# Where the convolution and the recurrence stand: a share of their steps beside the second half's projections, the others between the attention units

### What is the reference?

```python
def conformer_conv_mixer(a_val, a_gate, w, b, ln_g, ln_b):
    u = a_val * jax.nn.sigmoid(a_gate)
    u = causal_dwconv(u, w, b)
    u = layer_norm(u, ln_g, ln_b)
    return jax.nn.silu(u)

def rg_lru(x, w_a, b_a, w_i, b_i, lam):
    B, S, C = x.shape
    xh = x.reshape(B, S, LRU_HEADS, C // LRU_HEADS)
    r = jax.nn.sigmoid(jnp.einsum('bshi,hij->bshj', xh, w_a).reshape(B, S, C) + b_a)
    i = jax.nn.sigmoid(jnp.einsum('bshi,hij->bshj', xh, w_i).reshape(B, S, C) + b_i)
    log_a = -LRU_C * r.astype(jnp.float32) * jax.nn.softplus(-lam.astype(jnp.float32))
    a = jnp.exp(log_a)
    bterm = jnp.sqrt(-jnp.expm1(2.0 * log_a)) * (i * x).astype(jnp.float32)

    def combine(e1, e2):
        a1, b1 = e1
        a2, b2 = e2
        return a1 * a2, a2 * b1 + b2

    _, h = lax.associative_scan(combine, (a, bterm), axis=1)
    return h.astype(x.dtype)

def griffin_recurrent_mixer(b_x, b_gate, cw, cb, w_a, b_a, w_i, b_i, lam):
    u = causal_dwconv(b_x, cw, cb)
    h = rg_lru(u, w_a, b_a, w_i, b_i, lam)
    return h * jax.nn.gelu(b_gate)

...
              g_ffn_pre, w_up, ffn_conv_w, ffn_conv_b, w_down, g_ffn_post):
    cos, sin = rope_tables(x.shape[1], HEAD_DIM)
    for l in range(DEPTH):
        h = rms_norm(x, g_mix_pre[l])
        a_val, a_gate, b_x, b_gate, q, k, v = jnp.split(h @ w_in[l], IN_SPLITS, axis=-1)
        y_a = conformer_conv_mixer(a_val, a_gate, conv_w[l], conv_b[l], conv_ln_g[l], conv_ln_b[l])
        y_b = griffin_recurrent_mixer(b_x, b_gate, lru_conv_w[l], lru_conv_b[l], lru_w_a[l],
                                      lru_b_a[l], lru_w_i[l], lru_b_i[l], lru_lambda[l])
        y_c = dilated_attention_mixer(q, k, v, cos, sin)
        y = jnp.concatenate([y_a, y_b, y_c], axis=-1) @ w_out[l]
        x = x + rms_norm(y, g_mix_post[l])
        h = rms_norm(x, g_mem_pre[l])
        mem_n = rms_norm(mem, g_mem_kv[l])
        y = memory_cross_attn(h, mem_n, w_mem_q[l], w_mem_kv[l], w_mem_o[l])
        x = x + rms_norm(y, g_mem_post[l])
        h = rms_norm(x, g_ffn_pre[l])
        u = causal_dwconv(h @ w_up[l], ffn_conv_w[l], ffn_conv_b[l])
        gt, up = jnp.split(u, 2, axis=-1)
        y = (jax.nn.gelu(gt) * up) @ w_down[l]
        x = x + rms_norm(y, g_ffn_post[l])
    return x
```

### What does the change do?

All 85 steps remain. Steps 0 to 34 run behind the slots 5 to 39 of the second half's 40 projection tiles, one per slot, on each of the three engines; steps 35 to 84 are spread over the 80 units, 5 steps on 8 units. Banks 6 and 7 are held for the steps, so the second half's projections go round six banks. The recurrence's rounds take both channel groups of the first half before the second half; the carry gets a column for each channel group. The diagonal matrices are made in ten parts rather than eight, starting at the first slot. A staging buffer and the Sigmoid's buffer get places of their own in the on-chip memory. In the diff, functions that only moved are left out.

```diff
@@ -374,35 +374,51 @@
 
 
 
-    GROUPS = [(g, tq) for g in range(2) for tq in range(2)]
+    def slots(h):
+
+        some = []
+        for g in range(2):
+            some += [("b_x", g, 2 * h + tq, 4 + g) for tq in range(2)] + [("b_gate", g, 2 * h + tq, 6 + g) for tq in range(2)]
+            for tq in range(2):
+                some += [("rope", (g, j), 2 * h + tq, 8 + 4 * g + j) for j in range(4)]
+                some += [("v", 8 * h + 4 * g + 2 * tq + j, 2 * h + tq, None) for j in range(2)]
+        for ch in range(2):
+            for tq in range(2):
+                some += [("a_gate", ch, 2 * h + tq, 2 + ch), ("a_val", ch, 2 * h + tq, ch)]
+        return some
+
+
+
+    STEPS_FROM, STEPS, LATE = 5, 85, 35
+
+    def steps_project(n):
+        return [n - STEPS_FROM] if n >= STEPS_FROM else []
+
+    def steps_mix(t):
+
+        at = [LATE + (STEPS - LATE) * i // 80 for i in (t, t + 1)]
+        return range(at[0], at[1]) if t < 80 else []
 
     def pe_project(pe, weave, l, h):
         if l == 0 and h == 0:
             run(pe_stat_x(pe, (l, "mix_pre", 0)))
         if h == 0:
             weave.add(pe_stat_x(pe, (l, "mix_pre", 1)), 4)
-        for i, (g, tq) in enumerate(GROUPS):
-            if tq == 0:
-                pe_tiles(pe, l, h, (("b_x", g, 4 + g), ("b_gate", g, 6 + g)))
-            tb = 2 * h + tq
-            for j in range(4):
-                pe_proj(pe, ("rope", l, g, tb, j // 2, j % 2), ("in", l, h, 8 + 4 * g + j), h_rhs(tb), h_events(l, "mix_pre", tb), used=tq == 1)
-            for j in range(2):
-                pe_v(pe, l, 8 * h + 2 * i + j)
+        else:
+            bk.held.update({6: "steps", 7: "steps"})
+        for n, (name, i, tb, w) in enumerate(slots(h)):
+            if name == "v":
+                pe_v(pe, l, i)
+            else:
+                tile = ("rope", l, i[0], tb, i[1] // 2, i[1] % 2) if name == "rope" else (name, l, i, tb)
+                pe_proj(pe, tile, ("in", l, h, w), h_rhs(tb), h_events(l, "mix_pre", tb), used=tb % 2 == 1)
+            if h:
+                for k in steps_project(n):
+                    pe_beside(pe, l, k)
+            elif name in ("v", "a_gate", "a_val"):
                 weave.tick()
-        for ch in range(2):
-            for tq in range(2):
-                for name, w in (("a_gate", 2 + ch), ("a_val", ch)):
-                    tb = 2 * h + tq
-                    pe_proj(pe, (name, l, ch, tb), ("in", l, h, w), h_rhs(tb), h_events(l, "mix_pre", tb), used=tq == 1)
-                    weave.tick()
         weave.finish()
-
-    def pe_tiles(pe, l, h, some):
-        for name, ch, w in some:
-            for tq in range(2):
-                tb = 2 * h + tq
-                pe_proj(pe, (name, l, ch, tb), ("in", l, h, w), h_rhs(tb), h_events(l, "mix_pre", tb), used=tq == 1)
+        bk.close_tile("steps")
 
...
@@ -420,53 +436,63 @@
             run(act_pre(act, (l, "mix_pre", 0)))
         if h == 0:
             weave.add(act_pre(act, (l, "mix_pre", 1)), 2)
-        for i in range(8):
...
-            weave.tick()
+        else:
+            act_lambda(act, l)
+        for n, (name, i, tb, _) in enumerate(slots(h)):
+            if h and n < 10:
+                act_diag(act, l, n)
+            if name == "b_x":
+                act_b_x(act, l, i, tb)
+            elif name == "b_gate":
+                act_b_gate(act, l, i, tb)
+            elif name == "v":
+                act_v(act, l, i)
+            elif name == "a_gate":
+                act_a_gate(act, l, i, tb)
             if h:
-                act_diag(act, l, i)
-        for ch in range(2):
-            for tq in range(2):
-                tb = 2 * h + tq
-                tile = ("a_gate", l, ch, tb)
-                before = [("glu", l, *glu_at(4 * h + 2 * ch + tq - 2))] if 4 * h + 2 * ch + tq >= 2 else []
-                for w in bk.due("act", ("full", tile), *stored(l, 0), *before):
-                    act.wait_ge(*w)
-                act.activation(out=SGT[:, tq, :], in_=ps[bk.bank(tile)], func=AF.Sigmoid).then_inc(
-                    *bk.hit("glu_s", ("glu_s", l, ch, tb), ("emptied", tile)))
+                for k in steps_project(n):
+                    act_beside(act, l, k)
+            elif name in ("v", "a_gate"):
                 weave.tick()
         weave.finish()
 
...
+    def act_a_gate(act, l, ch, tb):
+        tile = ("a_gate", l, ch, tb)
+        n = 4 * (tb // 2) + 2 * ch + tb % 2
+        before = [("glu", l, *glu_at(n - 2))] if n >= 2 else [("y_used", l - 1, "ffn_post", 1, 7)] if l else []
+        for w in bk.due("act", ("full", tile), *before):
+            act.wait_ge(*w)
+        act.activation(out=SGT[:, tb % 2, :], in_=ps[bk.bank(tile)], func=AF.Sigmoid).then_inc(
+            *bk.hit("glu_s", ("glu_s", l, ch, tb), ("emptied", tile)))
...
     def act_diag(act, l, part):
 
         if part == 0:
             for w in bk.due("act", ("ident", l), ("par",), ("h", l, "mix_pre", 7, 1), *stored(l, 1)):
                 act.wait_ge(*w)
-        for n in range(8 * part, min(8 * part + 8, 62)):
+        for n in range(7 * part, min(7 * part + 7, 62)):
             ins = act.activation(out=DGS[:, n // 31, n % 31, :], in_=IDENT, func=AF.Identity, scale=par(l, "conv_w", n))
             if n % 31 == 30:
                 ins.then_inc(*bk.hit("diag", ("diag", l, n // 31)))
...
@@ -484,24 +510,27 @@
             run(dve_pre(dve, (l, "mix_pre", 0)))
         elif h == 0:
             weave.add(dve_post(dve, (l - 1, "ffn_post", 1), yf))
-        for i, (g, tq) in enumerate(GROUPS):
-            for qk in range(2):
-                dve_rope(dve, l, h, g, tq, qk)
+        else:
+            dve_lambda(dve, l)
+        for n, (name, i, tb, _) in enumerate(slots(h)):
+            if name == "rope" and i[1] % 2:
+                dve_rope(dve, l, h, i[0], tb % 2, i[1] // 2)
                 weave.tick()
-        weave.finish()
-        if h == 0:
-            for w in bk.due("dve", *stored(l, 0), *moved(l, 0)):
-                dve.wait_ge(*w)
...
+            if h == 0 and n == 32:
+                weave.finish()
+                for w in bk.due("dve", *stored(l, 0), *moved(l, 0)):
                     dve.wait_ge(*w)
-                dve.tensor_tensor(out=UPB[:, ch, 32 + tb * TB:32 + (tb + 1) * TB], in0=ps[bk.bank(tile)], in1=SGT[:, tq, :],
-                                  op=ALU.mult).then_inc(*bk.hit("glu", ("glu", l, ch, tb), ("emptied", tile)))
+                dve.memset(UPB[:, :, 0:32], 0.0).then_inc(*bk.hit("glu", ("upad", l)))
+                dve.memset(BX[:, :, 0:4], 0.0).then_inc(*bk.hit("glu", ("bpad", l)))
+            if name == "a_val":
...
+            if h:
+                for k in steps_project(n):
+                    dve_beside(dve, l, k)
...
@@ -691,7 +719,8 @@
                 pe_scores(pe, l, t)
             if 2 <= t < NU + 2:
                 pe_values(pe, l, t - 2)
-            pe_beside(pe, l, t)
+            for k in steps_mix(t):
+                pe_beside(pe, l, k)
...
@@ -716,7 +745,7 @@
 
     def it_at(it):
 
-        return it // 2, it % 2
+        return it % 2, it // 2
...
-            for w in bk.due("dve", ("biu", l, it), *([("carry", l, it - 1)] if hf else [])):
+            for w in bk.due("dve", ("biu", l, it), *([("carry", l, it - 2)] if hf else [])):
                 dve.wait_ge(*w)
-            dve.tensor_tensor_scan(out=T1, data0=T2, data1=T3, initial=CST[:, 16:17] if hf else 0.0, op0=ALU.mult, op1=ALU.add).then_inc(
+            dve.tensor_tensor_scan(out=T1, data0=T2, data1=T3, initial=CST[:, 16 + ch:17 + ch] if hf else 0.0, op0=ALU.mult, op1=ALU.add).then_inc(
...
@@ -1482,13 +1511,9 @@
 
     o = put("UPB", [128, 2, 32 + S], BF16, xa)
     o = put("BX", [128, 2, 4 + S], F32, o)
-    put("SGT", [128, 2, TB], F32, o)
     o = put("AC0", [128, 2, TB], F32, o)
     put("UB", [128, HT], BF16, o)
-    t["STG"] = []
-    for h in range(2):
-        put("STG%d" % h, [128, 4, 2, TB], BF16, (xa, xb)[h])
-        t["STG"].append(t["STG%d" % h])
+    put("STG0", [128, 4, 2, TB], BF16, xa)
     o = xb
     for name in ("U", "T1", "T2", "T3"):
         o = put(name, [128, HT], F32, o)
@@ -1507,10 +1532,12 @@
     o = put("VS", [128, 2, 4, 192], BF16, o)
     o = put("IDENT", [128, 128], BF16, o)
     o = put("GW", [128, 4, 128], BF16, o)
+    put("STG1", [128, 4, 2, TB], BF16, o)
     o = put("OS", [128, 2, 2, TB], F32, o)
+    put("SGT", [128, 2, TB], F32, o)
     o = put("R2", [128, 2, TB], F32, o)
     o = put("AC1", [128, 2, TB], F32, o)
-    t["AC"] = [t["AC0"], t["AC1"]]
+    t["AC"], t["STG"] = [t["AC0"], t["AC1"]], [t["STG0"], t["STG1"]]
 
     o = put("QM", [128, 8, S], BF16, z)
     o = put("YT", [128, 8, HT], F32, o)
```

More of the change, by code:

```diff
@@ L83, in open_tile @@
         b = self.next_bank if at is None else at
-        while at is None and b % banks or any(b + i in self.held for i in range(banks)):
+        while at is None and (b % banks or any(b + i in self.held for i in range(banks))):
             b = (b + 1) % 8
```

(79 more changed lines are left out.)

### Where does the old version spend its time?

The page is one execution under the profiler, slowest core; times in us unless marked ns, Lnnn a source line. Parts: engine busy times, 40 slices in busy tenths (PEclk is TensorE's granted clock), DMA queues, the critical chain, the costliest instruction groups (busy, mean ns, idle before and its releaser), DMA issues.

```text
span 2436.4 us, 33703 instructions; the slowest of 8 cores (2422.5 to 2436.4 us)
## 1 busy us (share of the span) xinstructions
PE 2168.2 (89%) x11964; PEld 1026.3 (42%) x12192; DVE 1226.5 (50%) x1271; ACT 1245.2 (51%) x1705; POOL 464.6 (19%) x540
## 2 busy tenths in 40 slices
PE   2989888878999999989997998889889999998895
PEld 0434544443434444444443454444533444443342
DVE  1543443354337870798054534343435497349923
ACT  2235887755565641545223467785456555234421
POOL 1100000011103440345110100001200244224520
PEclk8999999998999999999998999999999999999998
DMA  9556111653324554456466641044623446535633
GB/s 201 109 105 130 40 40 41 163 83 56 58 39 70 76 85 65 82 96 118 77 122 128 114 112 34 20 141 80 100 35 44 65 70 92 77 57 104 110 56 99
DMA packets 139810, 206.83 MB, mean 85 GB/s; under 512 B 56192, under 2 KB 70784, under 8 KB 139648
## 3 DMA queue, kind: packets, MB, share of 16 engines
q0 software_dynamic: 72160, 122.52, 34.8%
q1 hardware_dynamic: 67488, 82.14, 11.2%
HBM read 295.63 MB, written 23.07 MB: 131 GB/s over the span
## 4 chain that ended last, share of the span: by engine, by line
PE 63%; DVE 10%; issue 10%; ACT 9%; DMA 5%; SPq 1%; POOL 1%; DVEq 0%; ACTq 0%; POOLq 0%
PE psum L322 26%; PE psum L1199 12%; PE psum L311 8%; DMA WS<-w_in 3%; PE psum L704 2%; PE psum L415 2%; PE psum L642 2%; PE psum L671 2%; DVE UU L1251 2%; DVE GT L1251 2%; PE psum L207 2%; PE psum L639 1%; DMA WS<-w_up 1%; ACT PP L740 1%; DVE XA L294 1%
## 5 line engine op out<-in xcount | busy, mean ns | idle before, releaser
L322 PE MATMUL psum<-HB,WS 128*128 128x512 bf16 x1631 | 365.7, 381 | 27.4 <-DVE UU L1248 21.1
L322 PE MATMUL psum<-HA,WS 128*128 128x512 bf16 x1632 | 362.0, 380 | 11.8 <-DMA WS<-w_up 3.6
L1199 PE MATMUL psum<-G,WD 128*128 128x512 bf16 x1380 | 307.0, 379 | 1.5
L361 ACT ACTIVATE SQY<-psum 128x1024 bf16<-128x1024 f32 x96 | 98.2, 1022 | 370.2 <-PE psum L1199 251.1
L1292 POOL TENSOR_TENSOR G<-GT,UU 128x1024 bf16<-128x1024 f32 x88 | 220.6, 2507 | 205.9 <-ACT GT L1224 94.3
L322 PEld LDWEIGHTS psum<-HB,WS 128*128 128x128 bf16 x1664 | 162.1, 98 | 227.9 <-issue 37.4
L322 PEld LDWEIGHTS psum<-HA,WS 128*128 128x128 bf16 x1664 | 161.9, 98 | 206.8 <-issue 13.9
L1199 PEld LDWEIGHTS psum<-G,WD 128*128 128x128 bf16 x1408 | 137.7, 98 | 166.2
L523 DVE TENSOR_TENSOR RT<-psum,CSN 128x512 f32<-128x512 f32 x128 | 81.0, 683 | 169.5 <-PE psum L311 168.5
L1214 ACT ACTIVATE GT<-psum,PAR 128x1024 f32<-128x1024 f32 x88 | 106.2, 1207 | 116.0 <-PE psum L322 73.5
L1251 DVE SCALAR_TENSOR_TENSOR GT<-psum,PAR,GT 128x1023 f32<-128x1023 f32 x88 | 112.7, 1281 | 93.3 <-ACT GT L1214 88.5
(11 more groups left out here) (150 smaller groups left out, 3176.8 us busy)
## 6 DMA issues: line engine op xcount, KB each, us to landing
WS<-w_up POOLq DMA_DIRECT2D x176, 256.0 KB, 4.0
WD<-w_dn POOLq DMA_DIRECT2D x64, 352.0 KB, 4.4
VR<-vd SPq DMA_DIRECT2D x24, 768.0 KB, 6.0
WS<-w_in POOLq DMA_DIRECT2D x64, 256.0 KB, 5.7
XA<-xT SPq DMA_DIRECT2D x16, 512.0 KB, 10.7
XB<-xT SPq DMA_DIRECT2D x16, 512.0 KB, 14.5
WS<-w_out POOLq DMA_DIRECT2D x32, 256.0 KB, 4.0
WS<-w_mkv POOLq DMA_DIRECT2D x32, 256.0 KB, 5.0
```

What stands on the lines that cost most here:

```text
L322: mm = pe.matmul(ps[b + tq], WS[:, s, kc, :], rhs(kc, tq), start=kc == 0, stop=kc == 7)
L361: act.activation(out=SQY[:, slot, :], in_=pair(bk.bank(tile)), func=AF.Square).then_inc(*bk.hit("sq", ("sq", nm, oc)))
L1199: mm = pe.matmul(ps[b + tq], WD[:, n % 3, i, :], G[:, gc, tbs(tq)], start=gc == 0, stop=gc == NGC - 1)
```

### How long did it take before?

| what | value |
|---|---|
| time, median of 3 runs | 2436.21 us (2433.18 to 2436.32) |
| the profiled execution's own time; its span on the slowest core | 2437.89 us; 2436.4 us |
| TensorE busy | 2168.2 us (89%) |
| VectorE busy | 1226.5 us (50%) |
| ScalarE busy | 1245.2 us (51%) |
| chain that ended last: TensorE, VectorE, ScalarE, DMA, issue | 63%, 10%, 9%, 5%, 10% |

### What did the forecast say?

TensorE was taken to bound the projections and nearly fill the attention; 12 to 14 us won there less 3 to 4 us of stall gave about 10 us per layer, 20 in all: 2436 to 2416 us, range 2394 to 2436.

### Did it help?

Change in run time: +1.2%.

The changed kernel is slower: 1.0115 times the time of the kernel before, 95% interval 1.0095 to 1.0135, or about 28 us. The profiled execution took 2458.78 us (span 2457.2 us on its slowest core, core 1) against 2437.89 us; the range forecast was 2394 to 2436 us.

The account below looks back on a forecast made before the run.

Parts of the forecast that it names:

- some ten extra loads: Second half's projections: Exp and Ln between Gelu and Sigmoid add some ten table loads of 1.28 us on ScalarE.
- the strongest way to the slower side: Projections: gates hold TensorE 15 us more than attention gives back per layer, about 2455 us; slower by over 0.2%: 0.10.
- Step 1: Attention to projections: about 31 us of convolution, with gates and one layer norm 33 us, moves on TensorE, winning nothing itself.
- Step 2: Second half's projections: table loads and TensorE waiting for late gates and layer norm cost 3 to 4 us per layer.
- Step 4: Attention units: thinner side work, ScalarE losing about 35 of 184 us, wins about 12 to 14 us per layer.

### Why was the prediction wrong?

The forecast was 2416 us, 20 us faster; the kernel became 1.15% slower, about 28 us. Per layer the forecast was 10 us won, and the traces place 9.0 us lost, so it was 19 us off: 11 to 12 us in the stall of the projections, 6 to 8 us in the attention.

**The main cause.** The moved steps use Exp and Ln, and beside the projections they stand between Gelu and Sigmoid evictions in ScalarE's queue. The second half's projections of layer 0 went from 3 to 14 table loads of 1.283 us, and TensorE, which runs the projections and the steps in one order, waited behind them. With Gelu and Sigmoid replaced by a plain copy in that half, no load was left there, projections and attention together fell from 325.5 to 313.9 us per layer (316.5 us before the change), and the time was 0.9983 of the kernel before (0.9966 to 1.0000). The prediction had counted some ten extra loads and named this stall as the strongest way to the slower side, but priced it at 3 to 4 us per layer. For that way it wrote about 2455 us; 15 us more than the attention gives back, in each of two layers, is 30 us and would be 2466.

**Step 1, moved matmul time is worth nothing by itself: right.** 136 matmuls moved per layer. At the pace of an undisturbed place (four matmuls in 0.87 us, 0.216 us each) they are 29.4 us, a little under the 33 us used.

**Step 2, 3 to 4 us of stall in the projections: wrong, it was 15.** The stretch grew by 44.3 us, 29.4 of them moved matmuls. New waits of TensorE sum to 10.4 us on the profiled core: 4.3 behind the Sigmoid, 2.4 for the diagonal matrices, 1.5 for the convolution's eviction, 1.4 behind VectorE's rotation, 1.0 behind the Gelu, 0.9 for the layer norm, less a wait of 1.1 us for a weight that is gone. The rest stands in TensorE's busy time, which grew by 34.0 us for 29.4 us of matmuls. 3.0 of these 4.6 us are matmuls at a lower granted clock behind two of the waits: 12 that take 2.92 us elsewhere took 4.64 us behind the wait of 2.4 us, and 8 that take 1.89 us took 3.18 us behind one of 2.1 us; the other 1.6 us are not placed. The table loads are the larger part of the 15 us: without the switches the stretch was 9.8 us shorter (112.7 for 122.5 us). Of the 5 us that stayed, most are recorded waits for other work of ScalarE and VectorE (4.1 us on one core), which the prediction had not priced apart.

**Step 3, not seen: the ring of six banks starts again at bank 0.** A step that opens a tile in bank 6 or 7 also moved the place in the ring, so consecutive projection tiles shared bank 0 and waited for the eviction just begun. With the ring kept the time fell from 1.0115 to 1.0057 of the kernel before, but projections and attention by 2.4 us per layer only. It is not the root: then the gates' and the layer norm's matmuls waited instead (7.1 us in layer 0), and with the functions replaced and the ring left as it was those waits fell to 1.4 us. The ring kept and the functions replaced in one kernel was not tried.

**Step 4, thinner side work frees 12 to 14 us in the attention: it freed 5.9, and the spread cost time.** The attention fell by 35.3 us, 29.4 of them moved matmuls, so 5.9 us was won. The prediction expected it from shorter waits behind the exponentials and the output eviction, since the side work would be spread thinner. The waits behind the exponentials stayed (16.5 us before, 16.4 after), although ScalarE's work there fell by 27 us (183.6 to 156.6; the prediction had 35); those behind the eviction fell from 8.3 to 5.3 us. With the 50 steps left put one per unit on units 0 to 49, the attention took 6 us less than with them spread over all 80 (197.0 against 203.0 us), although the last 30 units then ran alone. That is about 12 us won against the kernel before, the lower end of the 12 to 14, without the thinning that was to win it. And with all steps among the units, 85 steps dealt to 80 units took 7.9 us more per layer than one step per unit (324.8 against 316.9 us), so the same work at slightly other places is enough. TensorE's idle time there goes with the places: a unit's exponentials, or the eviction of an output that the next product needs, stand behind a step of ScalarE or VectorE, and it depends on which step meets which unit. Which of the meetings cost most was not taken apart further.

**The parts together, per layer.** Against one step per unit with none moved (316.9 us), moving 35 steps and leaving the others one per unit gives 320.9 us, dealing all 85 steps to 80 units with none moved 324.8 us, the change as it is 325.5 us, and the change without the switches 313.9 us. The trace places 18 of the 28 us in these stretches; the rest is spread between executions and stays open.

The Trainium skill, page "ScalarE: Activation LUTs", section "Rules for kernel authors", says to group functions by table set and finish one set before switching. The traces agree: 11.6 us per layer hung on it.

### What carries over to other kernels?

Before moving work into another stage, list the function sets of ScalarE on both sides and count the loads that the new order makes; an engine with idle time in sum (ScalarE was busy 32 of 70 us in the projections before) still delays the bound engine at the places where it is late. Where a helper hands out banks in turn, look at what a tile with a fixed place does to the turn. And idle time behind in-order queues was not won here by thinning the work: its place decided, so try the placement alone, with nothing moved, first.

### What did the runs show of the hardware that was not expected?

A load took 1.283 us whatever the function, and the instruction after it started at once: load at 198.27 us, Exp at 199.56, next load at 200.36, Gelu at 201.66. The Trainium skill, page "ScalarE: Activation LUTs", section "What ACT_TABLE_LOAD costs", gives about 1283 ns, which these rows confirm, and a drain of about 1380 ns beside it, which they don't: load and function together fill the queue with no gap of that size.

A short wait cost more than its length in some places. In the changed kernel (core 1, layer 0) the granted clock was 0.66 in the five us from just before the end of TensorE's wait of 2.40 us for the diagonal matrices (158.4 to 163.4 us), and 0.83 in ten us around its waits of 1.54 and 2.13 us for ScalarE (0.80 at the same place of layer 1): part of these stretches ran at 1.2 GHz, the rest at 2.4 GHz. Behind the wait of 1.04 us at 198.40 us the clock stayed at 1.00 and the eight matmuls took their 1.89 us. In the columns of the stretches above:

```profile
158.40:163.40 5.00, 4.02 (x11) 1.50 (x12) 3.77 (x5) 5.00 (x18) 0.00 (x0) 0.66 0.08 20
235.00:245.00 10.00, 6.33 (x24) 2.38 (x22) 2.98 (x5) 8.55 (x12) 0.00 (x0) 0.83 0.29 72
```
